# First gate columns of a gated convolution with the activations stationary, and a router stage by token tiles with unread products in TensorE's pauses

### What is the reference?

```python
# first block: x is the residual stream, 256 x 1024
x = x + g1 * (m @ w_out)                       # end of the token mixer
h = rms_norm(x, norm2_w) * (1 + sc2) + sh2
pg = softmax(h @ w_rg + b_rg)                  # 4 groups; the best one is taken
le = (h @ w_re + b_re).reshape(T, 4, 8)        # 32 experts; the best two of the group
# each group's tokens are gathered (products with 0/1 masks) and go through its 8 experts
...
# second layer: the gated convolution
b_gate, c_gate, u = split(rms_norm_2(x, gain) @ w_in, 3)     # 3 x 1024 columns
h = c_gate * u
conv = sum(conv_w[i] * pad(h)[i:i + s] for i in range(3))
x = x + rms_norm_2((b_gate * conv) @ w_out, gain2)
```

### What does the change do?

In the second layer, the first 512 gate columns (`cc` 0 and 1, two `tblk` steps) become one skewed `nblk` step (`cv`) with the tokens stationary. It leaves tokens on the partitions; behind the third block of gate columns a new step (`cctr`) makes eight transposes and ScalarE copies them to where the two blocks stood. The norm's scale, before this a row made by a product with ones, is applied to these columns by ScalarE per partition while it reads them.

In the first block, the output projection's last tile of tokens is finished in two column halves with a signal each (`by_half`), and VectorE and ScalarE take residual and mean square by halves (`res1`). Transposes, modulation and the router product go by token tiles. The router product has the tokens stationary and the 36 router columns moving, so its result needs no transposition. The masks of the counting products are bfloat16 copies, with the one-hot in bfloat16 too. `spin(n, o)` issues n products of 128 columns in bfloat16 whose result nobody reads: 40 ahead of the second tile's transposes, 24 ahead of the counting products, 48 ahead of the gathering. One weight tile's low part moves from ahead of the second tile's scaling to behind it, and others with it.

```diff
@@ -232,11 +232,14 @@
             for c in (6, 7):
                 add("mixv", c, 1, 0, which)
         elif layer == 1:
+            add("nblk", ("cv", 0), 4, 4)
             for d in ("cc", "cu", "cb"):
-                for c in range(4):
+                for c in range(2 if d == "cc" else 0, 4):
                     add("tblk", (d, c), 1, 2)
-                    if (d, c) == ("cc", 0):
+                    if (d, c) == ("cc", 2):
                         add("scales", layer, 1)
+                    if (d, c) == ("cc", 3):
+                        add("cctr", None, 2)
         else:
             add("nblk", ("gv", 0), 4, 4)
             add("tblk", ("gq", 0), 1, 2)
...
@@ -1029,23 +1037,27 @@
                     tile_wait(act, next(x.k for x in steps if x.name == "cmod" and x.arg == a) + 3)
                     act.wait_ge(mod_cols, MODS.index(a))
                     act.copy(MROW, ACC[0:2, mod_bank(a), :]).then_inc(mod_rows, 1)
-                elif s.name in ("norm", "gather"):
-
-                    j = 1 if s.name == "gather" else a
-                    for q in (0, 2) if j < 2 else ():
+                elif s.name == "gather":
+                    for q in (0, 2):
                         full_wait(act, u + q)
                         for c in range(2):
                             ch = 2 * q + c
                             ins = act.activation(XF[:, ch, :], v2(u + q)[:, c, :], ACT.Identity,
-                                                 bias=MODC[:, 2 * j, ch:ch + 1],
-                                                 scale=MODC[:, 2 * j + 1, ch:ch + 1])
+                                                 bias=MODC[:, 2, ch:ch + 1], scale=MODC[:, 3, ch:ch + 1])
                         ins.then_inc(done[(u + q) % WB], 1)
-                        if s.name != "norm":
-                            for x in (q, q + 1):
-                                done_wait(act, u + x)
-                                x_split(x, XTh)
-                    if j == 1 and s.name == "norm":
-                        x_parts_hi(1)
+                        for x in (q, q + 1):
+                            done_wait(act, u + x)
+                            x_split(x, XTh)
+                elif s.name == "norm":
+                    j = a
+                    for t in range(NT if j == 1 else 0):
+                        full_wait(act, u + 2 * t)
+                        for c in range(4):
+                            ins = act.activation(XF[:, c, t * P:t * P + P], v4(u + 2 * t)[:, c, :], ACT.Identity,
+                                                 bias=MODC[:, 2, c:c + 1], scale=MODC[:, 3, c:c + 1])
+                        ins.then_inc(done[(u + 2 * t) % WB], 1)
+                        x_parts_hi(t)
+                    if j == 1:
                         split.upto(s.k + 4)
                     if j == 2:
                         for t in range(NT):
...
@@ -1078,10 +1090,10 @@
                     for t in range(NT if a != ("gg", 1) else 0):
                         if skewed(s):
                             hear_dve()
-                        dst = {"z": ZS, "va": VA}[kind][:, t, :] if kind in ("z", "va") else \
+                        dst = {"z": ZS, "va": VA, "cv": CCN}[kind][:, t, :] if kind in ("z", "va", "cv") else \
                             {"sv": VT, "gv": GV, "gg": GG}[kind][:, t, 512 * c:512 * c + 512]
                         ev(units_of(s)[t], dst, ACT.Silu if kind in ("z", "gg") else ACT.Copy,
-                           scale=HS[:, 0, t:t + 1] if kind in ("sv", "gv", "gg") else 1.0)
+                           scale=HS[:, 0, t:t + 1] if kind in ("sv", "gv", "gg", "cv") else 1.0)
                         if skewed(s):
                             split.upto(s.k + s.nk + 2 + 2 * t)
                 elif s.name == "scales":
...
@@ -1198,12 +1210,17 @@
                     nacc += 1
                 elif s.name == "res1":
                     nacc += 1
-                    for t in range(NT):
-                        h_wait()
-                        mean_sq_h(t, 0)
-                        split.upto(s.k + 2 + t)
+                    h_wait()
+                    mean_sq_h(0, 0)
+                    for c in range(2):
+                        nh += 1
+                        if c:
+                            split.upto(s.k + 2)
+                        act.wait_ge(h_ready, nh)
+                        ins = act.activation(area(13348 + 512 * c, 512), H[:, 1, 512 * c:512 * c + 512], ACT.Square, scale=float(D) ** -0.5,
+                                             accum_out=SS[:, 1 + c:2 + c])
+                    tell_dve(ins)
                     act.preload_act_table_set("natural_log_exp_and_others")
-                    x_parts_hi(0)
                 elif s.name == "res2":
                     nacc += 1
                     for t in range(NT):
...
@@ -1249,6 +1266,9 @@
                     tell_dve(act.activation(QI, CUM[:, :, P:S], ACT.Exp))
                 elif s.name == "gscore" and a % 2:
                     split.upto(s.k + SPL)
+                elif s.name == "cctr":
+                    for t in range(NT):
+                        ev(u + t, CB[:, 0:4, t * P:t * P + P], src=v4(u + t))
                 elif s.name == "gktr":
                     ev(u, KTK)
                 elif s.name == "gexp" or s.name == "gkeys" and a > 0:
...
@@ -1550,6 +1570,18 @@
                             ins.then_inc(acc_full, 1)
                         elif t == NT - 1:
                             ins.then_inc(used, 1)
+                for c in range(2 if by_half else 0):
+                    for j in range(n - tail, n):
+                        ins = mm3(ACC[:, 2 * NT - 2 + c, :], xs_(x, kcs[j], S - P, S),
+                                  w(k + j, 512 * c, 512 * c + 512), False, j == n - 1)
+                        if c == 1:
+                            ins.then_inc(used if j < n - 1 else acc_full, 1)
+                    if c == 0:
+                        ins.then_inc(half_full, 1)
+
+            def spin(n, o):
+                for _ in range(n):
+                    mm(o[:, 0:P], IDB[:], DROP[:])
 
             for s in steps:
                 u, a = s.u, s.arg
...
@@ -1600,20 +1632,20 @@
                             ins = mm(ACC[:, mod_bank(a), c:c + 1], MROW[:, c * P:c * P + P], cst("one")[0:2, 0:1])
                     ins.then_inc(mod_cols, 1)
                 elif s.name == "norm":
-                    for t in range(NT if a < 2 else 0):
-                        pe.wait_ge(xs_ready, NT + t + 1)
-                        for q in range(4):
-                            if t == 0:
-                                begin(u + q)
-                            for c in range(2):
-                                ins = tr(bank(u + q)[:, (2 * c + t) * P:(2 * c + t + 1) * P],
-                                         XS[:, t, (2 * q + c) * P:(2 * q + c + 1) * P])
-                            if t == NT - 1:
-                                fin(ins, u + q)
+                    for q in range(4 if a < 2 else 0):
+                        t, half = divmod(q, 2)
+                        begin(u + q)
+                        if q == 2:
+                            pe.wait_ge(masks_set, 1)
+                            spin(40, bank(u + q))
+                        if half == 0:
+                            pe.wait_ge(xs_ready, NT + t + 1)
+                        for c in range(4):
+                            ins = tr(bank(u + q)[:, c * P:c * P + P],
+                                     XS[:, t, (4 * half + c) * P:(4 * half + c + 1) * P])
+                        fin(ins, u + q)
                     if a == 2:
                         norm_tr(a, 0)
-                    if a == 4:
-                        norm_tr(a, 1)
                     if a >= 2:
                         nxt += 4
                     norm_u = None if a == 0 else s.quads if a >= 2 else [u, u + 1, u + 2, u + 3]
...
@@ -1835,30 +1867,27 @@
                         pe.wait_ge(logits_free, SBH * (1 + a // 4))
                     rows_acc(XT if a == 0 else OT, range(KC), s.k, True, True, x_waits=a in (0, 2),
                              norm=1 + 2 * a if a else None, mixed=(u - 4, u - 2) if a == 3 else None,
-                             heads=mixed if a in (1, 4) else None)
+                             heads=mixed if a in (1, 4) else None, by_half=a == 0)
                 elif s.name == "router":
                     begin(u)
-                    for kc in range(KC):
-                        if kc % 2 == 0:
-                            done_wait(pe, norm_u[kc // 2])
-                        ins = mm(bank(u)[0:36, 0:S], SMW[:, kc, 8:44], XF[:, kc, :], kc == 0, kc == 7)
+                    for t in range(NT):
+                        for kc in range(KC):
+                            if kc % 4 == 0:
+                                done_wait(pe, norm_u[2 * t + kc // 4])
+                            ins = mm(bank(u)[:, 64 * t:64 * t + 36], XF[:, kc, t * P:t * P + P],
```

(147 more changed lines are left out.)

### What did one profiled run look like?

The page is one execution under the profiler, slowest core; times in us unless marked ns, Lnnn a source line. Parts: engine busy times, 40 slices in busy tenths (PEclk is TensorE's granted clock), DMA queues, the critical chain, the costliest instruction groups (busy, mean ns, idle before and its releaser), DMA issues.

```text
span 1882.6 us, 30220 instructions
## 1 busy us (share of the span) xinstructions
PE 1809.0 (96%) x10998; PEld 1568.8 (83%) x10998; DVE 1247.4 (66%) x1690; ACT 1078.9 (57%) x1546; POOL 87.9 (5%) x81
## 2 busy tenths in 40 slices
PE   6999999799999989999989999999999999999998
PEld 3997779688878779799979889988789998978997
DVE  5677676799989857565556665556565556656555
ACT  6556565477878747654453554455554445665443
POOL 2000000100000000100010100010110001000000
PEclk8899999899999989999989999999999999999999
DMA  8655754399999944355555566554355555436552
GB/s 334 140 169 196 260 175 130 107 335 370 347 347 368 350 143 130 134 192 191 188 168 162 174 194 191 186 177 146 128 169 189 185 188 180 135 120 189 184 189 79
DMA packets 104328, 373.67 MB, mean 198 GB/s; under 512 B 12968, under 2 KB 13552, under 8 KB 104226
## 3 DMA queue, kind: packets, MB, share of 16 engines
q1 hardware_dynamic: 101010, 362.29, 56.5%
q0 software_dynamic: 3216, 9.97, 2.3%
HBM read 369.06 MB, written 3.15 MB: 198 GB/s over the span
## 4 chain that ended last, share of the span: by engine, by line
PE 87%; DVE 5%; ACT 5%; issue 2%; DMA 1%; POOL 0%; SPq 0%; DVEq 0%; POOLq 0%; ACTq 0%
PE work L1403 53%; PE acc L1403 32%; DVE s_wlo L769 2%; ACT s_whi L762 2%; PE work L1412 2%; ACT s_xth L961 1%; DMA s_raw<-in_weights 1%; ACT s_xf L1174 1%; DVE s_xtl L2263 0%; DVE s_h L2252 0%; POOL s_rs L819 0%; ACT s_arena L937 0%; DVE s_arena L2495 0%; DVE s_xs L2244 0%; ACT s_xf L1021 0%
## 5 line engine op out<-in xcount | busy, mean ns | idle before, releaser
L769 DVE TENSOR_TENSOR s_wlo<-s_raw,s_whi 128x1024 fp32r<-128x1024 f32 x666 | 802.0, 1227 | 413.5 <-ACT s_whi L762 412.1
L762 ACT CAST s_whi<-s_raw 128x1024 fp32r<-128x1024 f32 x684 | 702.3, 1049 | 462.3 <-PE work L1403 303.2
L1403 PE MATMUL work<-s_xth,s_whi 128*128 128x256 f32 x1696 | 486.3, 287 | 6.6 <-DVE s_wlo L769 4.9
L1403 PE MATMUL work<-s_xtl,s_whi 128*128 128x256 f32 x1696 | 482.2, 284 | 0.0
L1403 PE MATMUL work<-s_xth,s_wlo 128*128 128x256 f32 x1696 | 482.1, 284 | 0.0
L1403 PEld LDWEIGHTS work<-s_xth,s_whi 128*128 128x128 f32 x1696 | 327.7, 193 | 13.6 <-issue 11.6
L1403 PEld LDWEIGHTS work<-s_xtl,s_whi 128*128 128x128 f32 x1696 | 327.8, 193 | 1.3 <-issue 0.2
L1403 PEld LDWEIGHTS work<-s_xth,s_wlo 128*128 128x128 f32 x1696 | 327.7, 193 | 0.0
L1403 PE MATMUL acc<-s_whi,s_oth 128*128 128x512 f32 x768 | 301.5, 393 | 3.1 <-DVE s_otl L2209 3.1
L1403 PE MATMUL acc<-s_wlo,s_oth 128*128 128x512 f32 x768 | 299.8, 390 | 0.0
L1403 PE MATMUL acc<-s_whi,s_otl 128*128 128x512 f32 x768 | 299.5, 390 | 0.0
(11 more groups left out here) (323 smaller groups left out, 1668.2 us busy)
## 6 DMA issues: line engine op xcount, KB each, us to landing
s_raw<-in_weights SPq DMA_DIRECT2D x684, 512.0 KB, 4.3
s_gb<-in_brow POOLq DMA_DIRECT2D x12, 512.0 KB, 5.3
bias_rows<-s_arena POOLq DMA_DIRECT2D x1, 2048.0 KB, 47.0
s_h<-in_x SPq DMA_DIRECT2D x1, 1024.0 KB, 11.5
s_arena<-bias_rows POOLq DMA_DIRECT2D x2, 512.0 KB, 8.1
out<-s_h SPq DMA_DIRECT2D x2, 512.0 KB, 2.8
s_cst<-in_cst SPq DMA_DIRECT2D x1, 900.0 KB
s_arena<-bias_rows POOLq DMA_DIRECT2D x2, 256.0 KB, 5.8
```

The lines of the kernel that those rows point to most:

```text
L762: act.copy(whi[:, k % SPL, :], raw[:, k % RAW, :]).then_inc(hi_made, 1)
L769: eng.tensor_tensor(wlo[:, k % SPL, :], raw[:, k % RAW, :], whi[:, k % SPL, :].bitcast(F32), ALU.subtract)\
L1403: return pe.matmul(o, lhs, rhs, start=start, stop=stop, **kw)
```

### How fast was the old version?

| | |
|---|---|
| time, median of 3 runs | 1883.57 us (1882.56 to 1884.62) |
| profiled execution, its own time | 1884.37 us |
| its span | 1882.6 us |
| TensorE (PE) busy | 1809.0 us, 96% of the span |
| PE's share of the chain of work that ended last | 87% |
| VectorE (DVE) busy | 1247.4 us, 66% |
| ScalarE (ACT) busy | 1078.9 us, 57% |
| mean granted TensorE clock | 0.981 |
| a weight tile's low part on VectorE | 1.227 us each |
| longest waits of PE | 7.7 us for a low part of weights; 6.1 us for the residual rows `s_h` of line 2252 |

### Faster or slower?

The edit saved 0.87% of the run time.

| | before | after |
|---|---|---|
| time, median | 1884.09 us (4 runs, 1882.56 to 1887.76) | 1870.22 us (4 runs, 1869.03 to 1870.85) |
| ratio after / before | | 0.9913, 95% interval 0.9896 to 0.9931 |
| span of the profiled execution | 1882.6 us | 1867.3 us |
| PE busy, share of the span | 1809.0 us, 96% | 1808.0 us, 97% |
| mean granted clock | 0.981 | 0.988 |

A forecast was written before the change was run, and what follows sets the result against it. TensorE was taken to bound the kernel (96% of the span), so time is won only where it waits or runs at the low clock. Router 6.5 us plus convolution 7 us made 13.5 us (0.7%): 1870 us, range 1865 to 1876.

The forecast's parts named there:

- 6.5 had been forecast: Router stage: gather starts 5.5 us earlier, plus about 1 us in the gather from the clock; 6.5 us.
- The convolution's 7 us: Start of the convolution: 8 us from the filled pause and the clock, less 1 us for transposing back.
- 5.7 + 1.1 + 1.6: Convolution: first tile's 24 products (about 5.7 us) fill the pause; clock gives 1.1 us at transposes, 1.6 us at products.
- the two costs named (1 and 0.5 us): Convolution: new transposes back cost 1 us of TensorE, fuller weight pipelines perhaps 0.5 us.
- the transposes': Convolution: with the clock staying up, the transposes of 1.94 us were to gain about 1.1 us.
- The allowance of 0.5 us for late weights: Convolution: fuller weight pipelines were to cost perhaps 0.5 us.
- the shorter chain of VectorE and ScalarE: Router, ahead of the gather: scaling by halves and no logits transposition start the gather 5.5 us earlier.
- The end of the router product: Router: working by token tiles, half done early, the product was to end near 349.5 us.
- The steps from there to the gather: Router, from reading the logits to the first gather product: the 5.8 us were to stay.
- the scaled second tile: Router: finishing the tile by halves, with low parts later, was to give it near 346.4 us, 3.7 us earlier.
- this stage repeats in TensorE's own time: Expert stage behind the router: an earlier start should carry through; no separate size given.
- The feared side: Unread products end after the data they bridge to, convolution weights come late: about 1888 us; chance of slower 0.03.

### Why was the prediction right, and where its steps were not?

**What made the kernel faster.** Two stretches became shorter, and behind the first 250 us no other changed by more than 0.2 us: the convolution's by 7.8 us (103.33 to 95.57 us between GpSimd's inverse roots on either side of it) and the router's by 6.1 us (429.89 to 423.75 us, from the last norm of the first mixer to the norm behind the experts). In the convolution TensorE no longer stands for 6.06 us ahead of the second token tile's transposes, because the first tile's products fill that time. In the router stage VectorE's chain to the gather is shorter and TensorE's clock stays at 1.00. Together that is 13.9 us, the measured difference of the medians (1884.09 to 1870.22 us). With the convolution's part alone its stretch was 95.57 us again and the router's as before (430.31 us), so the two add. The prediction was 13.5 us and 1870 us.

**How near the sum was, and why.** The total missed by 0.4 us, its parts by more. The convolution gave 7.8 us where 7 had been forecast, and the router's first expert started 5.7 us earlier where 6.5 had been forecast; the two errors cancelled. Another 0.65 us came behind the experts, for no reason that the prediction had. So the nearness of the total is in part luck. The convolution's 7 us were also added up loosely. By the prediction's own terms they are 5.7 + 1.1 + 1.6 = 8.4 us, taken as 8, and of the two costs named (1 and 0.5 us) only the first was taken off.

**Convolution: the mechanism was right, the size a little low.** The prediction said that the first token tile's products would fill TensorE's pause of 6.06 us and that the clock would stay up, 8 us, less 1 us for transposing back. Measured 7.8 us net, with 1.04 us for transposing back. The split holds roughly as well: with unread products in both old gaps the clock stayed at 1.00 and the stretch was 1.8 to 2.3 us shorter, so that the clock is about 2 us of it (predicted 2.7) and the filled pause what is left, about 5.5 us. The term that was too large is the transposes': with the clock up they took 1.38 us instead of 1.94 us in the same place, 0.6 us less where 1.1 had been forecast. The first 48 products took 5.9 us there instead of 7.2 to 7.6 us, about the 1.6 us of the forecast. The allowance of 0.5 us for late weights was not needed: TensorE's waits from the end of the MLP on are all listed here, and none is over 0.4 us (columns: us in total, times, longest).

```profile
PE work L1423 <- ACT s_xth L969: 0.4, 1, 0.4
PE work L1423 <- ACT s_whi L770: 0.2, 1, 0.2
PE work L1423 <- DVE s_xtl L2305: 0.2, 1, 0.2
```

**Router: the terms came out, but not for the reason given.** The prediction gave 5.5 us to the shorter chain of VectorE and ScalarE, ahead of the gather, and 1 us to the clock, in the gather. In the changed kernel the gather starts 4.9 us earlier behind the output projection (20.5 to 15.6 us) and takes 0.8 us less to the first expert. But the 4.9 us are not the shorter chain alone. Without the 112 unread products, when the clock falls, they are 2.1 us. The step of the prediction that failed is where the clock acts: it had been put at nothing ahead of the gather, and there it is worth 2.8 us in the new order (18.4 to 15.6 us). Over the whole way to the first expert the clock is worth 3.4 us in the new order (27.1 to 23.7 us) and 2.3 us in the old one (29.4 to 27.1 us), and the new order 3.4 us with the clock up and 2.3 us with it down. Which of the two is larger depends on which is taken first.

What the prediction had left out is the router product at the low clock. With the tokens stationary it is 32 records of 128 stationary columns instead of 16 of 36. At the upper clock that costs little, 1.95 and 1.98 us for its halves where the old form takes 3.62 us. At the lower clock the 32 take 6.88 us, and VectorE waits 1.97 us for them ahead of reading the logits. In the kernel before the clock had come back in the middle of the old product (4.21 us), so the old order had not shown this price. The new order makes the stage sensitive to the clock, and the unread products take that away where they keep the clock up.

**The end of the router product was forecast too early.** The prediction put it 6.75 us behind the output projection; it came after 9.5 us (350.63 - 341.12). At the upper clock this is not the product's length. Its second half started only 7.5 us behind the output projection, when ScalarE had the second tile modulated, and that stood in its list behind a cast of the first tile's rows:

```profile
346.15 0.84 ACT L960 CAST s_oth<-s_xs 128x768 fp32r<-128x768 f32 x1
...
347.07 1.53 ACT L1056 ACTIVATE s_xf<-work,s_modc 128x128 f32<-128x128 f32 x4
```

From the scaled second tile to this start it took 3.6 us (2.0 us before), and then 1.98 us for the half; the prediction had allowed 3.1 us for both. The miss did not show in the total because another step covered it. VectorE had two low parts of weights to make in that time (2.35 us from 348.60 us), as the prediction said, and read the logits without a wait 9.8 us behind the output projection, where 9.25 us had been forecast. The steps from there to the gather stayed at 5.8 us, as forecast, and the scaled second tile came 3.4 us earlier (forecast 3.7 us).

The Trainium skill says, under "LDWEIGHTS (loading the stationary operand)" in "TensorE: Matmul & The Clock Gate", that a load's time goes by the number of stationary columns, P / 1.2 ns whatever the contraction. By that rule 128 columns are an estimate of 107 ns. The trace agrees roughly for the upper clock (0.124 us a record of the new product, its 36 moving columns included) and not for the lower one (0.215 us): there the price nearly doubled, and the measurement decides.

**The experts carried the earlier start through.** Of 5.7 us at the first expert, 5.5 us were left at the residual behind them (412.52 to 407.03 us, counted from the last norm of the first mixer). The forecast that this stage repeats in TensorE's own time held. Without the unread products less was left, 1.5 of 2.3 us. The other 0.65 us came between the residual and the next norm (17.37 to 16.72 us). All five kernels with the new router stage have 16.35 to 16.85 us there and all three with the old one 17.4 to 17.7 us; why, no run tells.

**The feared side did not come.** In the changed kernel the unread products did not stand in the way: the 48 ahead of the gather took 2.84 us from 352.50 us and were done 1.4 us before its masks. In the two profiles in which the clock fell all the same, the 24 ahead of the counting products took 2.75 us instead of 1.51 us and held these up by 0.9 us, but the gather started 5.8 us behind the logits there too.

**What is not from the change.** The spans of the two profiles differ by 15.3 us, 1.6 us of it in the first 250 us, whose instructions are the same but for two mask copies. In profiles of other variants that beginning took 250 to 259 us.

### What carries over to other kernels?

A pause of TensorE ahead of a dependent stage can cost more than its length, because the products behind it may run at the low clock: here eight transposes took 1.94 us instead of 1.38 us with the clock up, and 48 products 7.6 us instead of 5.9 us. Fill the pause with real products of data that is ready (here a skewed step over the first token tile, about 5.5 us plus 2 us of clock), and only where there are none with unread ones, and read the granted clock behind them: where it fell all the same, they gave 0.3 us. When an order is changed so that small products are split, count the records and their stationary columns at both clock levels before crediting the shorter chain, and write down for each engine what stands in its list ahead of the next step. The router product was late for ScalarE's list, not for TensorE's.

### What did the runs show of the hardware?

- Filling one gap was not enough. With 88 unread products in the convolution's long pause and gaps of 1.08 and 1.20 us left behind them the granted clock fell to 0.69 in the 4 us that followed, and the stretch was 0.3 us shorter than without them; with 122 of them and 0.18 and 0.32 us left it stayed at 1.00 and the stretch was 1.8 us shorter.
- Unread products are no guarantee, and neither is a busy TensorE. The new router stage with all 112 of them was profiled in four kernels. In two (the changed kernel, and the one with 88 products in the convolution) the clock stayed at 1.00. In the other two it fell in the second half of the router product, which then took 3.4 to 3.5 us instead of 1.98 us, and the first expert started 1.2 to 1.3 us later. In one of these TensorE had been busy for 3.49 of the 4 us ahead and for 3.71 of the 4 us in which it fell. The two in which it stayed had reached the last norm of the first mixer after 249.5 and 249.9 us, the other two after 254.7 and 256.5 us; whether this is the reason no run tells.
- The same instructions at the start of the kernel take different times: 249.5 us to the first mark in one profile and 258.7 us in another, of two kernels alike up to there. The second was 3.7 us late after 76 us, 5.9 us after 120 us and 9.2 us at the mark. From 72 to 101 us the clock was 1.00 in the fast one and 0.88 in the slow one. The Trainium skill says, under "What's actually happening" in "TensorE: Matmul & The Clock Gate", that the gate's window runs on freely and is not reset when a kernel starts, so that the point at which the clock changes varies. The profiles agree in that this point differs between them; that the window is the reason no run shows. A difference of 2 us between whole runs of this kernel says little without its stages.
